# Dense value products: 64 tiles ahead of block 2's coefficients instead of 88, and two due slots moved

## The chip, the cores and the metric

One core of one Trainium2 chip. The metric is the device time of one execution in microseconds (us).

## What is computed

One layer of a decoder trunk on 512 prompt rows and 32 sample rows of width 2048, in f32. Attention and a gated spatial unit come first, then the PEER sub-layer: for each row, 8 heads choose 16 experts each out of 128 x 128 by product keys, so 128 slots a row.

```python
u = expert_u[idx]
act = jax.nn.gelu(jnp.einsum('thkd,td->thk', u, hb).astype(jnp.float32), approximate=False)
coef = (gate * act).astype(hb.dtype)
return jnp.einsum('thk,thkd->td', coef, expert_v[idx])
```

Residuals and a final RMSNorm follow. Only the last sum, over `expert_v`, is touched by the change.

## The kernel before, in words

The rows form five blocks: four of 128 prompt rows (0 to 3) and one of 32 sample rows, spread over 128 partitions. All of them are in one stream of slots (END = 544, line 2178 is one slot). In slot s GpSimd gathers one row of `expert_u` for each partition (line 2450, 128 x 8 KB = 1.05 MB, a ring of four buffers), VectorE multiplies and sums it, after each eight slots ACT does a GELU (L1408, due at the last slot of the eight) and VectorE multiplies the gates with it (L2080, at the slot after).

Every engine runs its own written order. A class `Side` holds little programs that yield a due slot; between two slots of the stream it issues what is due. The numbers are no times, they only set the order of instructions on each engine: a wait that is issued early holds back all that is behind it on that engine.

**The values.** For block 3 and the sample block (slots 384 to 543) the row of `expert_v` is gathered as well, LAG = 24 slots later, through another ring of four, and VectorE adds it (L2098). Blocks 0, 1 and 2 (DENSE = 3) do it as matrix products over the whole table: their coefficients are spread by one-hot products (L2069 on VectorE, L1427 on ACT, L1024 on TensorE, 32 quads for each block, block 2's due from slot 386.5 on, 0.4 slots apart), stored in `dense_coefs` in HBM (ACT, 2 MB each) and read back in chunks (`load_chunk`, SP queue, four tiles each, ring of three).

The table has 128 tiles of 128 experts. A tile's product (line 1032, in `tile_of_block`) takes a half of the columns (1024): two 512-column matmuls for each block, which the trace shows as four records. The sum for a half and a block fills two PSUM banks, so all three blocks of one half fit. The list TILES is the order on TensorE:

- the low pass, N_LOW = 128 tiles of the low half. The first EARLY_TILES, done ahead of block 2's one-hots, serve blocks 0 and 1 alone; the rest, behind the one-hots, serve all three;
- the high pass, again 128 tiles. The first EARLY_TILES are paired: the whole 1 MB of rows is loaded, the low half for block 2 (which missed it) and the high half for all three; the rest load 512 KB.

`t_tile` makes early tiles due from slot 291 on, 1.2 slots apart, the others at 401.3. `load_tile` runs six half-rows ahead (V_DENSE) on the SP queue; `load_chunk` takes 512 KB for early tiles and 768 KB for the others, and waits on that queue until the stores of the blocks that it needs have landed (`stage_stored`). The sorted list `loads` places the first chunks with block 2 behind the loads of the early tiles and of five more.

**The two due slots.** `reload` on ACT is due at T_LOW: it waits for the first N_LOW tiles, then copies the low sums of blocks 0 and 1 out of PSUM (L1451), whose banks the high pass needs (`low_free`). `end_high` on VectorE is due at T_HIGH: it waits for the last tile and for three reloads of `x_mid` into `x1_dense` (issued on SP when the last tile is used), then finishes blocks 0 to 2 (L2107, L2108, L2116, L2123). VectorE's order runs on to slot 575; the last adds (slots t up to 543) are at slot t + 24.

Of the kernel before, what the change touches and what calls it, by code (L numbers as in the profile page):

```python
# [123 lines left out]
CHUNKS = NKEY // JS  # L124
V_DENSE = 6
C_RING = 3
EARLY_TILES = 88
QUADS = P // 4
STAGE0 = R0 + RING * D
CB0 = HB0  # L130
# [3 lines left out]

TILES = [(0, i, (0, 1) if i < EARLY_TILES else (0, 1, 2)) for i in range(NKEY)]
N_LOW = len(TILES)
for _i in range(NKEY):
    if _i < EARLY_TILES:
        TILES.append((0, _i, (2,)))
    TILES.append((1, _i, (0, 1, 2)))  # L140
N_PAIRED = N_LOW + 2 * EARLY_TILES
assert EARLY_TILES % JS == 0 and N_LOW % 2 == 0 and V_DENSE % 2 == 0

# [107 lines left out]
def t_quad(b, q):  # L251
    return C_FROM[b] + 1.0 + C_STEP[b] * q


def t_tile(m):
    if m < EARLY_TILES:
        return t_quad(1, QUADS) + 3.0 + 1.2 * m
    return max(t_quad(1, QUADS) + 3.0 + 1.2 * EARLY_TILES, t_quad(2, QUADS) + 2.0)


T_LOW = 430
T_HIGH = 556
T_KEPT = 455
T_SAMPLE = 499

# [33 lines left out]
def trunk_step(nc, x_prompt, x_sample, cache_k, cache_v, c_prompt, c_sample, w_ada, b_ada, g_norm1, w_in,  # L299
# [3 lines left out]
    with ctx:  # L303
# [12 lines left out]
        def at(offset, *shape, rows=P):  # L316

            n = math.prod(shape)
            assert offset + n <= WORDS
            v = arena[0:rows, offset:offset + n]  # L320
            if len(shape) == 2:
                v = v.rearrange("p (a b) -> p a b", b=shape[1])
            if len(shape) == 3:
                v = v.rearrange("p (a b c) -> p a b c", b=shape[1], c=shape[2])
            return v
# [754 lines left out]
        def _(act):  # L1080
# [364 lines left out]
            def reload():  # L1445
                yield T_LOW
                act.wait_ge(u_done, 2 * SLOTS)
                act.wait_ge(tile_used, N_LOW)
                for b in range(2):
                    sums = ps[:, BANK[0, b]:BANK[0, b] + 2, :].rearrange("p a n -> p (a n)")  # L1450
                    A.copy(h2[b][:, 0:HALF], sums).then_inc(low_free, 1)  # L1451
                yield T_KEPT
                act.wait_ge(idx_ready, heads_of(2, PH))
                act.wait_ge(idx_ready, heads_of(3, PH))
                act.dma_start(gate2_kept, mod_dram[0, 5 * D:6 * D].partition_broadcast(P)).then_inc(kept_loaded, 16)
                act.dma_start(gfin_kept, g_final.partition_broadcast(P)).then_inc(kept_loaded, 16)
                yield T_SAMPLE
                act.wait_ge(gate_done, heads_of(SB, PH))
                for q in range(4):
                    r = slice(NS * q, NS * q + NS)  # L1460
                    act.dma_start(idx_rep[r, :], idx_all[0:NS, SB, r]).then_inc(slot_rep, 16)
                    act.dma_start(gate_rep[r, :], gate_all[0:NS, SB, r]).then_inc(slot_rep, 16)
                row = mod_dram[1, 5 * D:6 * D]
                act.dma_start(gate2_kept_s, bass.AP(row.tensor, row.offset, [[6 * D, DECB], [0, DECT], [1, D]])).then_inc(kept_s_loaded, 16)
# [4 lines left out]
            def square(b, i, junk):  # L1469
                c = (66 + b, (90, 91)[b == SB])[i] if b >= DENSE else 66 + b  # L1470
                cols = halves(b)[i] if b >= DENSE else slice(0, D)
                A.activation(junk, h2[b][0:ROWS[b], cols], ACT.Square, accum_out=stat[0:ROWS[b], c:c + 1]).then_inc(fin_sq[b // DENSE], 1)

            def root(b):
                act.wait_ge(fin_ms[b // DENSE], b % DENSE + 1)
                s1 = stat[0:ROWS[b], 66 + b:67 + b]
                A.activation(s1, s1, ACT.Sqrt).then_inc(fin_rt[b // DENSE], 1)
# [28 lines left out]
            def end_high():  # L1506
                for b in range(DENSE):
                    yield T_HIGH + b + 0.5
                    act.wait_ge(fin_x[0], 2 * (b + 1))
                    if b >= 2:  # L1510
                        act.wait_ge(fin_sq[0], b - 1)
                    square(b, 0, at(CB0 + D * (DENSE + b % 2), D))
                yield T_HIGH + 4.0
                for b in range(DENSE):
                    root(b)
                yield T_HIGH + 6.0
                for b in range(DENSE):
# [19 lines left out]
        def _(dv):  # L1537
# [562 lines left out]
            def end_block(b):  # L2100
                for half in range(2):
                    cols = slice(half * HALF, (half + 1) * HALF)
                    sums = ps[:, BANK[half, b]:BANK[half, b] + 2, :].rearrange("p a n -> p (a n)")
                    if half == 0 and b < 2:
                        sums = h2[b][:, cols]
                        dv.wait_ge(low_free, b + 1)
                    link(V.tensor_tensor(sums, sums, gate2_kept[:, cols], ALU.mult))  # L2107
                    V.tensor_tensor(h2[b][:, cols], x1_dense[b][:, cols], sums, ALU.add).then_inc(fin_x[0], 1)  # L2108

            def mean(b):  # L2110
                ms = stat[0:ROWS[b], 66 + b:67 + b]
                dv.wait_ge(fin_sq[b // DENSE], b + 1 if b < DENSE else 2 * (b - DENSE + 1))
                if b >= DENSE:
                    other = 91 if b == SB else 90
                    link(V.tensor_tensor(ms, ms, stat[0:ROWS[b], other:other + 1], ALU.add))
                V.tensor_scalar(ms, ms, 1.0 / D, EPS, ALU.mult, ALU.add).then_inc(fin_ms[b // DENSE], 1)  # L2116
# [32 lines left out]
            def end_high():  # L2149
                for b in range(DENSE):  # L2150
                    yield T_HIGH + b
                    if b == 0:
# [3 lines left out]
                    end_block(b)  # L2156
                yield T_HIGH + 3.5
                for b in range(DENSE):
                    mean(b)
                yield T_HIGH + 5.0  # L2160
                for b in range(DENSE):
# [346 lines left out]
```

## Time and profile before

| what | us |
|---|---|
| median of 3 runs | 3746.93 (3736.11 to 3747.65) |
| profiled execution, its own time | 3736.59 |
| its span | 3734.9 |
| TensorE, VectorE, ACT, GpSimd busy | 3060.1, 2350.5, 574.6, 1019.7 |
| DMA moved | 1351.61 MB, mean 362 GB/s |

Events of this change in the trace, by the records of each line: tile products start at 2061 us; block 2's one-hots lie from 2411.7 to 2508 us, with the products of nine early tiles between them; the first tile with three blocks starts at 2531 us; the low pass ends at 2739 us, the high pass at 3565 us; slot 384 starts at 2398 us, slot 408 at 2531.8, slot 432 at 2715.3 and slot 543 at 3625.7; add 528, which VectorE does in slot 552, starts at 3652 us. Busy time is of an engine, the DMA share is the mean over its 16 engines (records overlap a little, so 1.02 is full), and PEclk is the granted share of TensorE's clock.

### The profile page before, as it was taken

To read this page: it belongs to the slowest core of one execution; us is meant where nothing else is said; L and a number is where in the kernel's file an instruction comes from. 1 tells how busy PE (TensorE), PEld (TensorE's weight loads), DVE (VectorE), ACT (ScalarE), POOL (GpSimd) and SP (SyncE) were. 2 spreads that over 40 slices of the span, in tenths; PEclk is the share of its full clock that TensorE was granted. 3 is DMA by queue.
4 is the path that set the end of the run, shared out by engine and by line. 5 is a ranking of instruction groups with operands and counts; after the bars stand their busy time and mean duration, and the time that the engine had idled before them with its cause. 6 is when DMAs were issued, how large, how long until landed. Compare 5 with 4: busy or idle time off the path is not lost.

```text
span 3734.9 us, 28635 instructions
## 1 busy us (share of the span) xinstructions
PE 3060.1 (82%) x9975; PEld 1838.6 (49%) x9975; DVE 2350.5 (63%) x3568; ACT 574.6 (15%) x1367; POOL 1019.7 (27%) x779
## 2 busy tenths in 40 slices
PE   4999998869996567797885898768999999999910
PEld 1333443733332434433664555556776667777710
DVE  3110114889995864557778767877756676665688
ACT  1000111121110444411244000150000000000001
POOL 3000001234333421124322322324332222222263
PEclk8999999989998778888886999989999999999965
DMA  9999655989999699989888999989999999999996
GB/s 312 394 362 369 246 191 182 350 314 402 408 340 376 234 381 409 399 326 363 322 311 318 413 416 417 415 269 416 417 402 420 420 420 419 420 419 417 417 416 233
DMA packets 314609, 1351.61 MB, mean 362 GB/s; under 512 B 26345, under 2 KB 75497, under 8 KB 194809
## 3 DMA queue, kind: packets, MB, share of 16 engines
q0 software_dynamic: 106912, 749.72, 50.1%
q1 hardware_dynamic: 155002, 559.79, 38.7%
q10 hardware_dynamic: 52552, 40.27, 3.4%
q8 instruction: 80, 1.31, 0.1%
q14 instruction: 63, 0.52, 0.0%
HBM read 1309.89 MB, written 38.96 MB: 361 GB/s over the span
## 4 chain that ended last, share of the span: by engine, by line
PE 39%; DMA 36%; DVE 14%; issue 7%; ACT 3%; POOL 1%; SPq 0%; DVEq 0%; ACTq 0%; POOLq 0%
DMA arena<-in_expert_v_dram,arena 18%; PE ps L1032 10%; PE ps L628 7%; DMA arena<-in_expert_v_dram 5%; DVE arena L2178 5%; PE ps L787 4%; PE ps L837 4%; DMA arena<-in_cache_k_dram 3%; PE ps L719 3%; DMA arena<-in_expert_u_dram,arena 3%; PE ps L586 2%; DVE arena L2098 2%; DMA arena<-in_w_ada_dram 2%; DMA arena<-in_w_in_dram 2%; PE ps L616 2%
## 5 line engine op out<-in xcount | busy, mean ns | idle before, releaser
L2178 DVE CUSTOM_DVE_ANT_0 arena<-arena 128x2048 f32<-128x2048 f32 x544 | 1242.1, 2290 | 333.9 <-DMA arena<-in_expert_u_dram,arena 328.7
L1032 PE MATMUL ps<-arena 128*128 128x512 f32 x3072 | 1360.5, 603 | 108.8 <-DMA arena<-in_expert_v_dram 53.6
L2450 POOL DMA_INDIRECT arena<-in_expert_u_dram,arena x544 | 762.6, 1402 | 1713.8 <-DVE arena L2178 1520.3
L1032 PEld LDWEIGHTS ps<-arena 128*128 128x128 f32 x3072 | 942.9, 309 | 520.9 <-issue 173.4
L2098 DVE SCALAR_TENSOR_TENSOR arena<-arena 128x2048 f32<-128x2048 f32 x158 | 371.6, 2352 | 210.5 <-issue 200.6
L837 PE MATMUL ps<-arena 128*128 128x512 f32 x896 | 409.2, 610 | 0.4 <-DVE arena L2029 0.2
L2450 POOL DMA_INDIRECT arena<-in_expert_v_dram,arena x160 | 214.4, 1340 | 431.1 <-DVE arena L2098 387.5
L586 PE MATMUL ps<-arena 128*128 128x128 f32 (+3 forms) x954 | 159.6, 321 | 173.6 <-DMA arena<-in_cache_k_dram 51.0
L628 PE MATMUL ps<-arena 128*128 128x512 f32 x640 | 291.2, 609 | 9.3 <-DMA arena<-in_w_in_dram 9.3
L837 PEld LDWEIGHTS ps<-arena 128*128 128x128 f32 x896 | 169.5, 194 | 245.1 <-issue 236.9
L586 PEld LDWEIGHTS ps<-arena 128*128 128x128 f32 (+3 forms) x954 | 129.3, 170 | 240.2 <-issue 81.9
L787 PE MATMUL ps<-arena 128*128 128x288 f32 (+1 forms) x896 | 217.0, 404 | 3.3 <-DMA arena<-in_w_query_dram 2.4
L1024 PE MATMUL ps<-arena 128*128 128x128 f32 x768 | 135.2, 336 | 93.6 <-ACT arena L1427 93.5
L1408 ACT ACTIVATE arena<-arena 128x8 f32<-128x8 f32 x68 | 14.4, 211 | 1260.9 <-DVE arena L2178 1260.8
L628 PEld LDWEIGHTS ps<-arena 128*128 128x128 f32 x640 | 120.9, 194 | 175.3 <-issue 175.3
L787 PEld LDWEIGHTS ps<-arena 128*128 128x128 f32 x896 | 174.0, 196 | 41.8 <-issue 3.1
L1024 PEld LDWEIGHTS ps<-arena 128*128 128x128 f32 x768 | 122.1, 240 | 127.2 <-ACT arena L1427 111.0
L1090 ACT ACTIVATE arena<-ps 128x512 f32<-128x512 f32 (+5 forms) x255 | 127.7, 535 | 320.1 <-PE ps L586 308.2
L2069 DVE TENSOR_TENSOR arena<-arena 128x1024 f32<-128x1024 f32 x96 | 116.4, 1222 | 50.7 <-PE ps L1024 44.3
L1427 ACT ACTIVATE arena<-arena 128x128 f32<-128x128 f32 x384 | 122.4, 390 | 160.8 <-DVE arena L2069 160.2
L616 PE MATMUL ps<-arena 128*32 128x512 f32 x768 | 107.2, 670 | 47.1 <-DMA arena<-in_w_ada_dram 42.7
L1669 DVE TENSOR_TENSOR arena<-ps,arena 128x512 f32<-128x512 f32 x6 | 4.1, 690 | 220.9 <-PE ps L616 220.9
(246 smaller groups left out, 1749.2 us busy)
## 6 DMA issues: line engine op xcount, KB each, us to landing
arena<-in_w_ada_dram SPq DMA_DIRECT2D x96, 1024.0 KB, 10.7
arena<-in_expert_v_dram SPq DMA_DIRECT2D x88, 1024.0 KB
arena<-in_expert_v_dram SPq DMA_DIRECT2D x168, 512.0 KB
arena<-in_w_in_dram SPq DMA_DIRECT2D x80, 1024.0 KB, 8.8
arena<-in_w_query_dram SPq DMA_DIRECT2D x36, 1024.0 KB
arena<-in_w_out_dram SPq DMA_DIRECT2D x32, 1024.0 KB, 5.0
arena<-dense_coefs SPq DMA_DIRECT2D x42, 768.0 KB
dense_coefs<-arena ACTq DMA_DIRECT2D x12, 2048.0 KB, 18.4
```

What stands on the lines that cost most here:

```text
L586: ins = TT(ps[0:cols, bank, at_col:at_col + rows], src, ident[0:rows, 0:rows])
L616: ins = MM(ps[QUAD * j:QUAD * j + QUAD, 4, :], c_t[:, k, :], w[:, j, :], start=(k == 0), stop=(k == KD - 1))
L628: ins = MM(ps[:, banks[b], :], h_ta[:, 4 * q + k, b * P:(b + 1) * P], w[:, k, :], start=(q + k == 0), stop=(q + k == 6))
L787: ins = MM(ps[:, 2 + o, 0:n], w[:, k, o * P:(o + 1) * P], lhs[:, 4 * q + k, 0:n], start=(q + k == 0), stop=(q + k == 6))
L837: ins = MM(ps[:, b, :], lhs[:, 4 * q + k, cols_b(b)], w[:, k, :], start=(q + k == 0), stop=(q + k == 6))
L1024: ins = MM(ps[:, n % 2, i * P:(i + 1) * P], one_hot[n % 2][:, 1, i * P:(i + 1) * P], one_hot[n % 2][:, 0, i * P:(i + 1) * P], start=True, ...
L1032: ins = MM(ps[:, BANK[half, b] + c, :], weights, dense_v[m % V_DENSE][:, c * NC:(c + 1) * NC], start=(m == FIRST_TILE[half, b]), stop=(m = ...
L1090: turn_taken(A.activation(dst, src, func), key)
L1427: A.activation(hot, hot, ACT.Copy, scale=slot_t[:, 0, 4 * q + i:4 * q + i + 1]).then_inc(hot_scaled, 1)
L2098: V.scalar_tensor_tensor(out=acc, in0=value, scalar=scale, in1=acc, op0=ALU.mult, op1=ALU.add).then_inc(add_done, 1)
L2178: V.tensor_tensor_reduce(out=u_slot[s % RING], in0=u_slot[s % RING], in1=h2[b], scale=1.0, scalar=0.0, op0=ALU.mult, op1=ALU.add, accum_ou ...
L2450: nc.gpsimd.indirect_dma_start(out=slot, out_offset=None, in_=table, in_offset=bass.IndirectOffsetOnAxis(ap=idx, axis=0),).then_inc(loaded ...
```

## The change

EARLY_TILES goes from 88 to 64, T_LOW from 430 to 436, T_HIGH from 556 to 552.

```diff
-EARLY_TILES = 88
+EARLY_TILES = 64
...
-T_LOW = 430
-T_HIGH = 556
+T_LOW = 436
+T_HIGH = 552
 T_KEPT = 455
```

What follows from it in the order of the work: TILES has 320 entries, not 344. 64 low tiles and not 40 stand behind block 2's one-hots, with three blocks each; 64 tiles and not 88 are paired, and 64 and not 40 are high only. The number of products, tiles times blocks, is 768 either way. Early tiles are due up to slot 366.4 and not 395.2, so none lies between block 2's one-hots. Single loads go from 168 to 192, paired ones from 88 to 64; chunks of 512 KB from 22 to 16, and those of 768 KB from 42 to 48.

## Rows read from the trace of the kernel before

**Rows 1.** The page: span, busy time, bytes of HBM.
```profile
span 3734.9 us, 28635 instructions
...
PE 3060.1 (82%) x9975; PEld 1838.6 (49%) x9975; DVE 2350.5 (63%) x3568; ACT 574.6 (15%) x1367; POOL 1019.7 (27%) x779
...
HBM read 1309.89 MB, written 38.96 MB: 361 GB/s over the span
```

**Rows 2.** Busy time by stretch, all engines; the first line names the columns.
```profile
core 0: us, PE busy (x) PEld busy (x) DVE busy (x) ACT busy (x) POOL busy (x), PEclk, DMA share, GB/s
2333.00:2398.00 65.00, 50.43 (x105) 31.69 (x104) 52.83 (x106) 4.07 (x8) 18.24 (x17) 0.95 1.02 416
2398.00:2411.70 13.70, 12.69 (x27) 7.81 (x27) 12.61 (x23) 1.49 (x4) 7.42 (x4) 0.88 1.01 414
2411.70:2508.00 96.30, 69.86 (x320) 55.94 (x320) 76.29 (x102) 60.74 (x168) 16.61 (x14) 0.89 0.81 285
2508.00:2531.00 23.00, 0.00 (x0) 0.00 (x0) 19.10 (x42) 0.00 (x0) 12.10 (x8) 0.50 0.98 365
2718.00:2741.50 23.50, 23.50 (x57) 16.85 (x56) 0.00 (x0) 1.93 (x3) 0.94 (x1) 1.00 1.01 413
2741.50:2760.00 18.50, 18.50 (x45) 13.31 (x44) 18.19 (x20) 2.98 (x6) 9.76 (x6) 1.00 0.91 341
2760.00:3565.00 805.00, 796.49 (x1841) 565.09 (x1839) 525.71 (x666) 23.26 (x44) 226.20 (x194) 1.00 1.01 419
3600.00:3652.00 52.00, 0.00 (x0) 0.00 (x0) 48.79 (x32) 1.70 (x3) 36.16 (x18) 0.50 1.01 410
3652.00:3735.00 83.00, 6.55 (x8) 0.96 (x8) 66.88 (x47) 10.38 (x16) 24.99 (x13) 0.52 0.56 210
```

**Rows 3.** Same view, for the products of line 1032 alone.
```profile
2061.00:2333.00 272.00, 241.37 (x512) 156.27 (x512) 0.95 1.02 416
2531.00:2739.30 208.30, 208.25 (x480) 148.31 (x481) 0.99 1.02 417
2739.30:3565.00 825.70, 817.19 (x1889) 579.98 (x1887) 1.00 1.01 417
```

**Rows 4.** Same view, for line 2178 (the u slots) alone.
```profile
2531.40:2717.55 186.15, 57.89 (x52) 0.99 1.02 417
```

**Rows 5.** VectorE in order of time: start, us, instruction, near 3665 us.
```profile
3664.95 1.22 DVE L2107 TENSOR_TENSOR arena<-arena 128x1024 f32<-128x1024 f32 x1
```

**Rows 6.** Waits, 2718 to 2742 us: total, times, longest.
```profile
ACT arena L1451 <- PE ps L1032: 89.9, 1, 89.9
DVE arena L2080 <- ACT arena L1408: 24.0, 1, 24.0
```

**Rows 7.** DMA queues and issues: count, KB each, median us to landing.
```profile
arena<-in_expert_v_dram SPq DMA_DIRECT2D x88, 1024.0 KB
arena<-in_expert_v_dram SPq DMA_DIRECT2D x168, 512.0 KB
...
arena<-dense_coefs SPq DMA_DIRECT2D x42, 768.0 KB
...
arena<-dense_coefs SPq DMA_DIRECT2D x22, 512.0 KB
...
arena<-x_mid SPq DMA_DIRECT2D x3, 1024.0 KB, 13.6
```

**Rows 8.** TensorE in order of time within block 2's one-hots.
```profile
2414.34 1.16 PE L1024 MATMUL ps<-arena 128*128 128x128 f32 x8 [3.14 <-ACT arena L1427]
2415.33 3.72 PE L1032 MATMUL ps<-arena 128*128 128x512 f32 x8
...
2496.29 1.16 PE L1024 MATMUL ps<-arena 128*128 128x128 f32 x8 [1.47 <-ACT arena L1427]
2497.94 2.08 PE L1024 MATMUL ps<-arena 128*128 128x128 f32 x8 [0.49 <-ACT arena L1427]
```

**Rows 9.** Waits, 2411 to 2508 us.
```profile
DVE arena L2069 <- PE ps L1024: 19.4, 10, 3.5
```

## The prediction

> **What bounds the kernel now.** I read the page first. TensorE is busy 82% of the span and VectorE 63% [rows 1]; both are averages over stages with other limits, so the table by stage decides [rows 2]. Its stretches are cut at the events of this change. From 2333 to 2411.7 us the DMA engines move 414 to 416 GB/s while TensorE works on early tiles. From 2411.7 to 2508 us block 2's one-hots are built: the DMA falls to 285 GB/s and VectorE is busy 76.3 of 96.3 us. From 2508 to 2531 us TensorE does nothing: the coefficients go out and come back. From 2531 to 3565 us two things are full at once, TensorE (some 99%) and the DMA (417 to 419 GB/s [rows 2]); only 2741.5 to 2760 us falls to 341. After 3600 us TensorE is idle and VectorE carries the tail.
>
> Two rates run side by side in the late stretch. TensorE paces the tiles: 480 product records in 208.3 us, or 40 tiles of three blocks at 5.21 us each; after that 1889 records in 825.7 us, 0.437 us each [rows 3]. A tile times a block is 4 records. What the DMA has left goes to the gathers, and these pace VectorE: 25 slots (52 records, two for each slot) in 186.2 us, 7.45 us a slot [rows 4]. So the end is set by bytes moved plus time in which the DMA is not full. TensorE was done at 3565 us, and VectorE asks for its last sums only near 3665, where L2107 starts [rows 5].
>
> One wait links the two rates. ACT reaches the copy of the low sums (due at slot 430) and waits 89.9 us for TensorE; its next GELU stands behind it, and VectorE waits 24.0 us for that [rows 6]. The DMA stays at 413 GB/s in that stall, because eight gathers are in flight, and dips to 341 only right after it [rows 2].
>
> **Bytes.** The change takes 24 tiles of 0.524 MB out of the second read, 12.6 MB, and fetches six chunks at 768 KB and not 512 KB, 1.6 MB more (today's counts are 88, 168, 42 and 22 [rows 7]). Net 11.0 MB less, 26 us at 419 GB/s. Split by place: before the late stretch 12.6 + 3.1 = 15.7 MB go away; in it the tiles' bytes stay (40 + 2x88 + 40 and 64 + 2x64 + 64 half-MB rows are both 256) and the chunks add 4.7 MB.
>
> **Early stretch.** Today 64 early tiles are through at about 2333 us (512 records from 2061 us [rows 3]). Until then nothing changes. After it the SP queue stops: the first chunk of three blocks waits for block 2's stores, and every later tile stands behind it. Nobody waits for these loads yet, so the wait itself costs nothing. The gathers get the whole DMA, but VectorE has 52.8 us of work in the 65 us from 2333 to 2398 and 12.6 in the next 13.7 [rows 2]. At most 12.2 + 1.1 us can go there; I take 12, as VectorE needs no more than some 350 GB/s then. TensorE no longer finishes a tile before it turns block 2's slots: 2 us.
> In the one-hot stretch nine tiles (3.72 us each [rows 8]) lie between the quads. VectorE waits 19.4 us there for the one-hot products [rows 9]. Without tiles a wait remains wherever three quads fall into one slot. I take 6 us off, bounds 0 and 19.4. Store and reload (23 us) stay. So late products begin 12 + 2 + 6 = 20 us earlier, at 2511 us; bounds 5 and 33.
>
> **The clock speaks against this part.** With TensorE idle from 2508 to 2531 us the granted clock is 0.50 (1.2 GHz); in the one-hots, where tiles keep it busy, it is 0.89, and eight one-hot products take 1.16 us at the full clock and 2.08 us at the lower one [rows 2, 8]. After the change TensorE is idle for some 60 us ahead of the one-hots and has only them to do, so more of them run at 2.08 us; that is why I take 6 us and not 15. The Trainium skill ("TensorE: Matmul & The Clock Gate", What's actually happening) says that the clock follows how busy the array has been lately, and is half when it has been idle. By that rule all 32 quads start low and stay there, each visible wait is 0.9 us longer, and the sum would have near 0 here, not 6; the trace agrees with the rule at 2508 to 2531 us and leaves open whether one-hots alone raise the clock.
>
> **Low pass and the copy.** Behind the one-hots stand 64 low tiles of three blocks, not 40: 64 x 5.21 = 333.4 us, and 2.2 us until VectorE is released (2739.3 to 2741.5 us today). Today that is 210.5 us, so the low pass ends 125.1 us later after its start. VectorE meets the wait at slot 440 and not 432: slot 436 is past the GELU due at slot 431 (and the gate at 433), so the next one held back is that of slot 439. Eight slots more at 7.45 us: it arrives 186.2 + 59.6 = 245.8 us after the start, and stalls 335.6 - 245.8 = 90 us. The same sum for today gives 24.3 us, against the measured 24.0. What hid today's stall, the gathers in flight (8 x 1.05 MB), is used up after 8.4 MB / 0.28 = 30 us (0.28 MB/us is 417 GB/s less the 138 that tiles and chunks take at 5.21 us each tile). The DMA then runs some 60 us at 138 GB/s: 16.7 MB not moved, 40 us lost. I expect this to be the largest term.
>
> **After the stall.** Less is left to move: eight slots of both gathers, 16 x 1.05 = 16.8 MB; in tiles 24 pairs gone and 24 single tiles come, 12.6 MB; the rings are full where today 6.7 of 8.4 MB had landed, 1.7 MB. Together 31.1 MB, 74.1 us at 419.5 GB/s.
>
> **The copy at 552.** The last sums are asked for four slots earlier. TensorE ends at 2846.6 + 448 x 4 x 0.437 = 3628 us, and the three reloads of x_mid need 13.6 us more [rows 7]. VectorE is there at about 3652 + 31 = 3683 us. No wait, 41 us of room. The tail is VectorE's own work (48.8 of 52 us, then 66.9 of 83 [rows 2]), and a changed order of it moves nothing: 0, bounds -5 and +5.
>
> **Sum.** -20 + 125.1 - 74.1 + 0 = +31 us. Cross-check by the DMA alone: -26 for bytes, +40 for the stall, and some +12 for 60 us of early stretch at 330 to 350 GB/s: +26. I take the first, 3736.6 + 31 = 3768 us. The profiled run (3736.6) lies at the fast end of the three; against their median of 3746.9 the same +31 would be 3778, which the range covers. A measurement here can tell about 0.3%, 11 us, from no change.
>
> **Rivals.**
> *The waits go by the clock rule* (part of slower, 0.12): early gain 5 us and not 20, so 3783. For it the clock of 0.50 as soon as TensorE is idle; against it the 0.89 in the one-hots.
> *The early stretch gives more* (0.18, within 0.3%): VectorE gets all 33 us back, and refilled rings shorten the tail, where gathers still hold it by a few us, by some 7 more: +125.1 - 33 - 74.1 - 7 = +11, 3748. For it the idle time of 12 + 1 + 20 us [rows 2]; against it that the one-hots keep their own chain.
> *Bytes decide* (faster, 0.12): the stall is hidden, and the time falls with the bytes, -26, to 3711. Its place is the copy at slot 436: it holds if TensorE is through 64 low tiles within about 30 us after VectorE comes to slot 440. That needs tiles of (246 + 30) / 64 = 4.3 us or less, or slots of 9.2 us or more. For it: a stall of 24 us costs almost nothing today. Against it: 5.21 and 7.45 us, both steady.
> *The wait at 552 binds* (in the slower share, small): it needs TensorE 41 us later or VectorE 41 us earlier. That the change does not do what it says I leave out: the order is written out by constants.
>
> **Chances.** Forecast 0.58, clock 0.12, together slower 0.70; same 0.18; faster 0.12. The range is 3738 to 3795: down to the second rival with 10 us of the first bound, up to the clock rival on the median's base.
>
> **What would show it.** Read from HBM falls from 1309.9 [rows 1] to near 1299 MB. ACT's wait at L1451 grows from 89.9 to some 150 us, and VectorE's at L2080 from 24 to 90. The DMA shows a hole of some 60 us near 140 GB/s around 2790 to 2850 us, and TensorE stays full. The first three-block tile starts near 2511 us and the last product ends near 3628. L2107 starts without a wait for TensorE. I am wrong if VectorE's stall is under 50 us, if the DMA holds 400 GB/s through it, or if late products begin before 2495 us.

## The result and the profile after

The changed kernel takes 3770.04 us, the median of 7 runs (3765.05 to 3785.51), against 3746.93 us for 7 runs of the kernel before (3732.47 to 3756.05). The ratio is 1.0079, with a 95% interval of 1.006 to 1.0098: slower by 0.8%. The forecast was 3768 us.

The page of the changed kernel, answering to [rows 1]; 11.0 MB less are read:

```profile
span 3768.3 us, 28611 instructions
...
HBM read 1298.88 MB, written 38.96 MB: 355 GB/s over the span
```

Busy time by stretch in the changed kernel, answering to [rows 2]. The columns are those of the first line; after the five engines stand the granted clock, the DMA share and GB/s.

```profile
core 0: us, PE busy (x) PEld busy (x) DVE busy (x) ACT busy (x) POOL busy (x), PEclk, DMA share, GB/s
2333.00:2379.60 46.60, 0.00 (x0) 0.00 (x0) 44.20 (x89) 1.80 (x4) 22.38 (x14) 0.50 0.90 340
2393.00:2478.80 85.80, 53.21 (x242) 47.66 (x243) 71.91 (x98) 57.36 (x161) 16.51 (x14) 0.62 0.74 247
2483.00:2506.60 23.60, 0.00 (x0) 0.01 (x1) 19.69 (x42) 0.15 (x1) 12.67 (x8) 0.52 0.96 358
2506.60:2754.20 247.60, 247.58 (x572) 176.52 (x573) 172.33 (x205) 8.18 (x15) 77.06 (x69) 0.99 1.02 417
2754.20:2780.00 25.80, 25.80 (x62) 18.54 (x61) 0.00 (x0) 0.00 (x0) 0.95 (x1) 1.00 1.02 416
2780.00:2842.00 62.00, 62.00 (x146) 44.56 (x145) 0.00 (x0) 3.09 (x3) 0.00 (x0) 1.00 0.39 138
2842.00:2862.00 20.00, 20.00 (x48) 14.37 (x47) 19.39 (x30) 3.20 (x6) 9.36 (x6) 1.00 0.89 346
2862.00:3600.00 738.00, 727.88 (x1682) 517.38 (x1682) 487.46 (x613) 20.17 (x39) 191.28 (x181) 1.00 1.01 418
3650.00:3683.00 33.00, 0.00 (x0) 0.00 (x0) 28.91 (x16) 0.21 (x1) 20.97 (x10) 0.50 0.99 399
3683.00:3768.00 85.00, 7.24 (x8) 1.07 (x8) 66.86 (x47) 10.38 (x16) 23.30 (x13) 0.50 0.54 203
```

The two rows that matter begin at 2754.2 and 2780 us. VectorE is at 0.00 for 87.8 us. In the first 25.8 us of it the DMA still moves 416 GB/s, in the next 62 only 138, while TensorE is full throughout. In the kernel before, the same stall was 24.0 us long, and the 23.5 us of it in [rows 2] were at 413 GB/s. The part at 138 GB/s is the hole that the kernel before does not have: 279 GB/s are missing for 62 us, 17.3 MB or 41 us of transfers.

The same view for the products of line 1032 (low pass behind the one-hots, then high pass) and, in the second fence, for line 2178, answering to [rows 3, 4]:

```profile
2506.60:2838.60 332.00, 331.98 (x768) 237.16 (x769) 0.99 0.90 367
2838.60:3624.40 785.80, 775.66 (x1793) 551.24 (x1791) 1.00 1.01 416
```

```profile
2507.00:2692.50 185.50, 57.31 (x51) 0.99 1.02 417
```

The low pass behind the one-hots has 768 records in 332 us, where it had 480 in 208.3: the same pace. The slots keep their pace: from the start of slot 408 to that of slot 432 it is 183.5 us before and 183.4 after, 7.64 us a slot.

The waits of the changed kernel from 2750 to 2850 us (total, times, longest), and the one wait of VectorE for one-hot products between 2393 and 2500 us, answering to [rows 6, 9]:

```profile
ACT arena L1451 <- PE ps L1032: 151.2, 1, 151.2
DVE arena L2080 <- ACT arena L1408: 88.2, 1, 88.2
```

```profile
DVE arena L2069 <- PE ps L1024: 12.5, 8, 3.0
```

The DMA queues and issues of the changed kernel, answering to [rows 7]:

```profile
arena<-in_expert_v_dram SPq DMA_DIRECT2D x192, 512.0 KB, 12.5
...
arena<-in_expert_v_dram SPq DMA_DIRECT2D x64, 1024.0 KB, 11.1
...
arena<-dense_coefs SPq DMA_DIRECT2D x48, 768.0 KB, 8.6
...
arena<-dense_coefs SPq DMA_DIRECT2D x16, 512.0 KB, 17.4
```

VectorE in order of time where the final sums begin, answering to [rows 5]. L2107 follows the add without idle time, so it waits neither for TensorE nor for the reloads:

```profile
3675.93 9.82 DVE L2098 SCALAR_TENSOR_TENSOR arena<-arena 128x2048 f32<-128x2048 f32 x4
3685.67 1.22 DVE L2107 TENSOR_TENSOR arena<-arena 128x1024 f32<-128x1024 f32 x1
```

### The profile page after: what moved, and what is told of

It reads as the page before. It is cut to its first block, busy times and chain, and to the rows that moved or that the text cites. A ratio compares the mean times of both kernels' runs of the same rounds, so it can differ in the third digit from the quotient of the medians.

```text
span 3768.3 us, 28611 instructions
## 1 busy us (share of the span) xinstructions
PE 3067.9 (81%) x9975; PEld 1853.0 (49%) x9975; DVE 2350.0 (62%) x3568; ACT 573.8 (15%) x1367; POOL 987.8 (26%) x779
## 4 chain that ended last, share of the span: by engine, by line
PE 38%; DMA 34%; DVE 18%; issue 6%; ACT 3%; POOL 1%; SPq 0%; DVEq 0%; ACTq 0%; POOLq 0%
DMA arena<-in_expert_v_dram,arena 18%; PE ps L1032 9%; DVE arena L2178 7%; PE ps L628 7%; DMA arena<-in_expert_u_dram,arena 7%; PE ps L787 4%; PE ps L837 4%; DMA arena<-in_cache_k_dram 3%; PE ps L719 3%; PE ps L586 2%; DVE arena L2098 2%; DMA arena<-in_w_ada_dram 2%; DMA arena<-in_w_in_dram 2%; PE ps L616 2%; PE ps L1024 2%
## 5 line engine op out<-in xcount | busy, mean ns | idle before, releaser
L2450 POOL DMA_INDIRECT arena<-in_expert_u_dram,arena x544 | 746.9, 1373 | 1703.1 <-DVE arena L2178 1518.0
L2450 POOL DMA_INDIRECT arena<-in_expert_v_dram,arena x160 | 198.2, 1239 | 510.7 <-DVE arena L2098 456.8
L1024 PE MATMUL ps<-arena 128*128 128x128 f32 x768 | 148.9, 361 | 104.3 <-ACT arena L1427 104.2
## 6 DMA issues: line engine op xcount, KB each, us to landing
arena<-in_w_ada_dram SPq DMA_DIRECT2D x96, 1024.0 KB, 11.5
arena<-in_expert_v_dram SPq DMA_DIRECT2D x192, 512.0 KB, 12.5
```

What stands on the lines that cost most here:

```text
L1024: ins = MM(ps[:, n % 2, i * P:(i + 1) * P], one_hot[n % 2][:, 1, i * P:(i + 1) * P], one_hot[n % 2][:, 0, i * P:(i + 1) * P], start=True, ...
L2450: nc.gpsimd.indirect_dma_start(out=slot, out_offset=None, in_=table, in_offset=bass.IndirectOffsetOnAxis(ap=idx, axis=0),).then_inc(loaded ...
```

## The experiments

Two theories were at stake. **Mine**: the loss is the stall at the low-sum copy, and of that only the part that outlasts the gathers in flight. **Rivals**: TensorE, with 48 more tile-block products behind the one-hots, sets the end; or VectorE's wait counts in full; or the copy at 552 or the low clock carries a part. Every diff is against the changed kernel, and every ratio against the kernel before on the same chip.

### The copy at 452

```diff
-T_LOW = 436
+T_LOW = 452
```

> The changed kernel with the low-sum copy due at slot 452 and not 436; nothing else differs. Theory (the stall empties the DMA): ACT reaches the copy behind the GELU of slot 447, some 300 us after the first three-block tile, and the next GELU held back is needed at slot 456, some 357 us after it, while the low pass ends after 336 us. VectorE's wait of 88 us goes, the hole in the DMA too: 16.7 MB at 418 GB/s, 40 us, so about 3730 us, some 15 us under the kernel before. TensorE must not wait for the copy. Rival 1 (the end is set by TensorE, which carries 48 more tile-block products behind the one-hots): no change, 3770 us, and a wait of some 40 us for TensorE appears at the copy of slot 552. Rival 2 (VectorE's wait counts in full): -88 us, 3682 us.

Measured 3731.6 us, ratio 0.9962 (0.9946 to 0.9978). The same 64 early tiles are now faster than the kernel before. Waits, and a stretch that takes in the place of the old stall:

```profile
ACT arena L1451 <- PE ps L1032: 32.2, 1, 32.2
```

```profile
2760.00:2860.00 100.00, 100.00 (x235) 71.83 (x234) 70.95 (x92) 5.22 (x8) 32.32 (x27) 1.00 1.02 417
```

ACT waits 32.2 us at the copy, VectorE not at all for ACT, and the DMA stays at 417 GB/s. From 1.0079 to 0.9962 is 44 us, 40 were expected. TensorE has the same products in the same order in both, and L2107 follows without a wait (last product 3639 us, L2107 at 3659), so the first rival falls; VectorE's wait of 88.2 us gave back half its length, so the second falls too.

### The copy at 430

```diff
-T_LOW = 436
+T_LOW = 430
```

> The changed kernel with the copy at slot 430 as before the change: 64 early tiles alone with the old due slot. Theory: VectorE comes to the held-back GELU eight slots earlier and waits 336 - 186 = 150 us; the DMA runs some 120 us and not 60 near 138 GB/s, 16.7 MB more not moved, so +40 us, 3810 us. Rival 1 (TensorE sets the end): 3770 us. Rival 2 (the wait counts in full): +62 us, 3832 us.

Measured 3817.0 us, ratio 1.0187 (1.016 to 1.0213). Its waits and the stall in two stretches:

```profile
ACT arena L1451 <- PE ps L1032: 213.5, 1, 213.5
...
DVE arena L2080 <- ACT arena L1408: 147.3, 1, 147.3
```

```profile
2705.00:2735.00 30.00, 30.00 (x71) 21.59 (x70) 2.30 (x2) 0.00 (x0) 1.88 (x2) 1.00 1.01 416
2735.00:2855.00 120.00, 120.00 (x281) 86.16 (x280) 0.00 (x0) 1.62 (x2) 0.00 (x0) 1.00 0.38 134
```

147.3 us of wait, 120 us at 134 GB/s. By the ratios it is 40 us above the change (1.0187 less 1.0079, of 3744), as expected; by the medians 47. So 64 early tiles with the old due slot would have cost more than twice as much (1.9% and not 0.8%); moving the copy to 436 was a help, but too short a step.

### The copy at 444

```diff
-T_LOW = 436
+T_LOW = 444
```

> The changed kernel with the copy at slot 444. Theory (a stall costs only what outlasts the gathers in flight): VectorE comes to the held-back GELU of slot 447 some 305 us after the first three-block tile, the low pass is through after 336 us, so it waits about 30 us; the eight gathers in flight cover about that much. So the time is that of the copy at 452, 3732 us within 5, although VectorE still waits 30 us. Rival (every us of the wait counts, as from 150 to 88 us of wait it seemed to: 62 us of wait, some 40 us of time): 20 us above the copy at 452, 3752 us.

Measured 3739.2 us, ratio 0.9991 (0.9973 to 1.001). The waits from 2800 to 2860 us, and the main part of the stall:

```profile
ACT arena L1451 <- PE ps L1032: 92.9, 1, 92.9
...
DVE arena L1866 <- ACT arena L1217: 32.2, 1, 32.2
```

```profile
2819.20:2845.50 26.30, 26.30 (x63) 18.93 (x62) 0.00 (x0) 2.45 (x3) 0.00 (x0) 1.00 0.84 342
```

VectorE does wait, 32.2 us, but not where I expected it: the first instruction held back is L1866, the end of a gate, whose exponential on ACT is due at slot 445, behind the copy. The DMA's mean is 342 GB/s over these 26.3 us, a loss of 2 MB or 5 us, and nearly all of it falls at the end: 409 GB/s up to 2840 us, 145 in the last 6.5 us of the wait. So the gathers in flight cover some 26 us here too. Behind the wait the DMA is at 344 GB/s for 18.5 us more, another 1.3 MB or 3 us; together 8 us. The time is 7.6 us above the copy at 452 by the medians and 11 by the ratios, whose intervals just overlap. I had said within 5 us, so this missed; it lies nearer to the 8 us of the rows than to the rival's 20, which the times alone hardly exclude. The first 30 us of a stall cost little, and by the rows not nothing.

### Only the copy moved, 88 early tiles

```diff
-EARLY_TILES = 64
+EARLY_TILES = 88
...
-T_HIGH = 552
+T_HIGH = 556
```

> The kernel before (88 early tiles, final sums at 556) with only the low-sum copy moved from slot 430 to 436. Theory: the low pass ends 210 us after the first three-block tile and VectorE needs the held-back GELU only after 246 us, so its wait of 24 us goes to 0. But that wait was covered by the gathers in flight, only the dip to 341 GB/s after it goes: 1.4 MB, 3 us, so 3744 us, not to be told from no change. Rival (VectorE's wait counts in full): -24 us, 3723 us.

Measured 3740.7 us, ratio 0.9991 (0.9974 to 1.0008). VectorE's wait of 24.0 us is gone, ACT's is down from 89.9 to 28.0 us, and the dip to 341 GB/s is gone too (420 for the same 18.5 us after the copy). No change can be told, and a gain of 24 us is excluded: the interval allows at most 10. A stall of 24 us was covered but for a few us.

### 76 early tiles

```diff
-EARLY_TILES = 64
+EARLY_TILES = 76
```

> The changed kernel with 76 early tiles, half way back; copy at 436, final sums at 552. Theory: the low pass behind the one-hots has 52 tiles, 52 x 5.21 + 2.2 = 273 us, against 246 us for VectorE at slot 440: a wait of 27 us, covered. 5.5 MB less than before the change, -13 us, of which the early stretch gives some back: 3738 us (3732 to 3744), far from the middle of 3747 and 3770. Rival (the loss grows evenly with the tiles behind the one-hots): 3758 us.

Measured 3738.8 us, ratio 0.9994 (0.9975 to 1.0012). VectorE's wait at the copy is the computed one:

```profile
DVE arena L2080 <- ACT arena L1408: 27.1, 1, 27.1
```

Half of the tiles moved, none of the loss: with 88, 76 and 64 tiles the waits are 24.0, 27.1 and 88.2 us (the first with the copy at 430). The loss follows the wait and not the tiles.

With the copy at 444 on top (T_LOW = 444):

> 76 early tiles, copy at slot 444, final sums at 552. Theory: the wait of 27 us at the copy goes, but it was covered, so only some 3 us: 3736 us against 3739 with the copy at 436. Between 88 and 64 tiles without a stall, so also between 3741 and 3732. Rival (a covered wait still costs VectorE its time): 20 us or more below 3739.

Measured 3736.4 us, ratio 0.9983 (0.9966 to 1.0). This is 0.0011 below the copy at 436, too little to tell, and the rival's 20 us are excluded.

### The final sums

```diff
-T_HIGH = 552
+T_HIGH = 556
```

> The changed kernel with the final sums due at slot 556 again. Theory: the tail is VectorE's own work and TensorE is done 60 us before it is asked, so 0 (within 5 us), 3770 us; the two waits for gathers at the very end, 4.1 and 1.3 us at 3733 and 3744 us, may shrink by some 2 us. Rival: the move to 552 carries part of the loss, and going back brings 10 us or more.

Measured 3777.4 us, ratio 1.0101 (1.0069 to 1.0132), against 1.0079 (1.006 to 1.0098). No gain from going back; whether it costs a few us stays open, since the intervals overlap. Then, without the stall, T_LOW = 452 and T_HIGH = 560:

> 64 early tiles, copy at slot 452, final sums at 560 and not 552. Without the stall VectorE comes to slot 552 only 6 us after the last product and its reloads, so there is little room there. Theory (the tail is VectorE's own work): the place of the final sums moves nothing, 3732 us within 5, no wait for TensorE in either. Rival (552 was late enough only by luck, its waits for gathers of 7 us ahead of the sums are lost time): 7 us better or worse.

Measured 3727.7 us, ratio 0.9964 (0.9944 to 0.9984), beside 0.9962 with 552. Eight slots move nothing that can be told.

### Early tiles between the one-hots

```diff
-        return t_quad(1, QUADS) + 3.0 + 1.2 * m
+        return t_quad(1, QUADS) + 3.0 + 1.7 * m
```

> The changed kernel with early tiles due 1.7 and not 1.2 slots apart, so that eight of the 64 lie between block 2's one-hots; the number of reads and products is the same. Theory on the early stretch: tiles between the quads keep the clock up there (mean near 0.9, and not 0.6) but stand in the way of the one-hot products: VectorE waits near 20 us for these and not 12.5, and the first three-block tile starts some 5 us later, counted from slot 384. The end moves by about 5 us, less than one look can tell. Rival (the low clock is the cost, and the tiles are free): the wait stays at 12 us or falls, and the one-hot stretch is not longer than 86 us.

One run, 3780.3 us. VectorE's wait for one-hot products, and the one-hot stretch:

```profile
DVE arena L2069 <- PE ps L1024: 24.9, 10, 4.2
```

```profile
2391.00:2489.30 98.30, 71.10 (x311) 53.86 (x309) 72.71 (x99) 58.32 (x161) 15.22 (x14) 0.84 0.78 258
```

The clock is 0.84 and not 0.62 as in the changed kernel, and VectorE waits 24.9 us and not 12.5. From slot 384 to the first three-block tile it takes 137.8 us (2378.2 to 2516.0) and not 126.3 (2380.3 to 2506.6): 11.5 us, where I had said 5. Some of it was won ahead of slot 384: counted from the first tile it is 458.6 and 452.0 us, 6.6 more. The slower clock is the smaller evil here; in this one run the tiles in the way of the one-hots cost more than it does.

### 48 early tiles

```diff
-EARLY_TILES = 64
+EARLY_TILES = 48
...
-T_LOW = 436
+T_LOW = 468
 T_HIGH = 552
-T_KEPT = 455
+T_KEPT = 468
```

> The changed kernel with 48 early tiles, the copy at slot 468 (and the two loads due at 455 at 468 too); final sums at 552. A look at where TensorE becomes the bound. Theory: no stall at the copy (low pass 80 x 5.21 = 417 us, VectorE at slot 472 after some 480 us), 18 MB less than before the change. But 672 tile-block products from about 2496 us end at 3671 us, the reloads land at 3685 us, and VectorE comes to slot 552 near 3640 us: a wait of some 45 us there, so about 3768 us. Rival (bytes alone decide once the stall is gone): no wait at slot 552, and some 3715 us.

One run, 3765.6 us. The waits that tell:

```profile
DVE arena L2107 <- DMA arena<-x_mid: 78.8, 1, 78.8
...
PE ps L1032 <- ACT arena L1451: 25.3, 1, 25.3
```

TensorE's last products, and the reloads behind them, now hold VectorE for 78.8 us. The time came out as expected, the parts less so: VectorE comes to slot 552 at 3604 us, not 3640, the first three-block tile starts at 2485 us, not 2496, and TensorE waits 25.3 us for a copy that is now due too late. That the last product ends at 3673 us, with 3671 expected, is two misses that cancel. This is the rival of TensorE as the bound, and here it is true: with 80 tiles behind the one-hots the final sums would have to move as well.

### A version ahead of both

```diff
-EARLY_TILES = 64
+EARLY_TILES = 56
...
-T_LOW = 436
-T_HIGH = 552
-T_KEPT = 455
+T_LOW = 456
+T_HIGH = 564
+T_KEPT = 456
```

> 56 early tiles, copy at slot 456 (and the two loads due at 455 at 456), final sums at 564. Theory: with no stall the bytes pay, 3.7 MB less than with 64 early tiles, -9 us, of which the longer hole in the early stretch (eight tiles, some 27 us at 350 and not 417 GB/s) takes 4.5 back: 3727 us. Low pass 72 x 5.21 + 2.2 = 377 us against some 417 for VectorE at slot 464, so no stall at the copy; last product near 3645 us, reloads 3659, VectorE at slot 564 near 3670, so no wait there. Rival (fewer early tiles give nothing more, TensorE begins to bind): 3732 us or more, with a wait at the final sums.

Measured 3725.2 us, ratio 0.9959 (0.9942 to 0.9975). Its only wait at the copy is ACT's:

```profile
ACT arena L1451 <- PE ps L1032: 9.9, 1, 9.9
```

The last product ends at 3641 us and L2107 starts at 3668, with room. It is the fastest median of the study, but cannot be told from 64 early tiles with the copy at 452 (0.9962, and 0.9964 with the final sums at 560). Both are ahead of the kernel before and of the change.

## Why the prediction was right, point by point

The difference of the two profiled spans is 3768.3 - 3734.9 = 33.4 us, the sum was 31. Its terms, with starts and ends read from the two traces:

| term | forecast | measured |
|---|---|---|
| already there at the first tile, where nothing has changed (2061.2 and 2054.6 us) | 0 | -6.6 |
| early stretch and one-hots, to the first three-block tile (2531.1 and 2506.6 us) | -20 | -17.9 |
| to the release of VectorE (2741.8 and 2842.5 us) | +125.1 | +125.2 |
| from there to the end (993.1 and 925.8 us) | -74.1 | -67.3 |

The mechanism was right: the stall, its length and what covers it. That the sum comes within 2 us of the measured difference is luck in part. 6.6 us were already there before anything had changed, and the last term was 6.8 us too hopeful; the two cancel.

- **Early stretch.** From slot 304 to 384 it is 302.7 us and not 313.2, 10.5 gained where I took 12, with the DMA at 340 GB/s (I had said some 350). The one-hots take 85.8 us from first to last and not 91.4, 5.6 gained where I took 6. The trace of the kernel before has eight tiles between the first and the last one-hot product (64 records), and not the nine that I counted; the 6 us do not hang on it.
- **The clock.** The row that spoke against the change was right about the clock: 0.50 while TensorE is idle, 0.62 in the one-hots, not 0.89. By this much the trace agrees with the Trainium skill ("TensorE: Matmul & The Clock Gate", What's actually happening). My reading of it, that all 32 quads would stay at the lower level and the gain be near 0, was not borne out. Of 13 groups of eight one-hot products that stand by themselves in the trace, six took 1.16 us and seven 1.88 to 2.08 us, so the clock did rise in between. And VectorE's wait for one-hot products fell from 19.4 to 12.5 us; that the tiles were out of the way is borne out by the one run with tiles put back, 24.9 us.
- **Low pass and stall.** This is the term that decides the sign. 335.9 us from the first tile to VectorE's release where 335.6 were worked out; a wait of 88.2 where 90 were; ACT's wait 151.2 where I said some 150. The 2 us are in the pace of the slots: 7.45 us divides the time to the end of slot 432 by 25 slots, while their starts lie 7.64 us apart. The cover lasted 25.8 us and not 30, and after it the DMA ran at a mean of 138 GB/s, the computed rate (126 once the last gathers were through, from 2790 us on). The copies at 430, 444 and 452 show that it is this wait, and how much of it, that is paid.
- **After the stall.** I was 7 us too hopeful. The bytes were right (HBM read fell by 11.01 MB), the rate too (418 GB/s). What I left out is the tail. Slot 528 comes at 3539.9 us before and at 3558.3 after, and from there to the end it is 195.0 and 210.0 us. The tiles go on for 25 us after slot 528 before and for 66 after, to 3624 us, and take their share of the DMA from the gathers. The runs that differ from the change only in the due slot of the copy bear this out:

| copy at | stall of VectorE, us | tiles go on after slot 528, us | slot 528 to the end, us |
|---|---|---|---|
| 430 | 147.3 | 5.7 | 197.0 |
| 436 (the change) | 88.2 | 66.1 | 210.0 |
| 444 | 32.2 | 121.4 | 228.3 |
| 452 | none | 130.1 | 230.9 |

This is also a part of why a stall costs less than its length: from the first three-block tile to slot 528 the copy at 452 is 65.5 us ahead of the change, and in the tail it gives 20.9 of them back, since the tiles still have to be moved.

- **The copy at 552.** Nothing in the trace waits on it, as forecast (last product at 3624 us, L2107 at 3686); the 3628 us in my sum belongs to the end of the low pass, 2844.4 us, and not to 2846.6 as written, which gives 3630. The runs show no gain in moving it back.
- **Base.** The median moved by 23.1 us and the ratio says 30 (22 to 37). My number, on the base of the profiled run, was 2 us from the median. On the base of the median, 3778, it would have been 8 over it. Since the profiled run of the kernel before lay 10 us under the median of its kernel, while that of the change is its median, the match to 2 us in the absolute time is luck as well; 31 against the ratio's 30 is the fair comparison.

The rival "bytes decide" was the right mechanism for another kernel: as soon as the copy is due late enough, 64 tiles give 0.9962. That is 14 us and not the 26 of the rival: by my cross-check the bytes give 26 and the early stretch, where the DMA is not full, takes some 12 back; no run separates the two. I had named its place, the copy, and put its condition on the speed of tiles and slots. The simpler way to meet it was the due slot itself.

## What to carry to other kernels

Where one engine's in-order program holds a wait for another's long pass, work out when both get there: here (tiles x 5.21 us) against (slots x 7.45 us) gave the stall within 3 us. Such a stall costs only a few us as long as the transfers in flight cover it (some 26 us here), and then it costs the share of the DMA that nobody fills; on a kernel whose end is set by bytes, that share is its price, not the wait of the engine. When work is moved behind such a point, move the point as far as the work: 24 tiles of 5.21 us are 17 slots, and the change gave it 6.

## What the runs showed of the hardware

- Eight gathers of 1.05 MB in flight beside a stream of tiles kept the DMA at 416 GB/s for 25.8 us after the last engine that asks for them had stopped, and at 413 for 23.5 us in the kernel before. When they ran out, the rate fell to 120 to 126 GB/s within 5 to 10 us, and behind the stall it took some 20 us at 341 to 346 GB/s to be full again.
- One-hot products with no tiles between them, TensorE busy 53 of 85.8 us, were granted a mean clock of 0.62 (0.84 with eight tiles between them, 0.89 in the kernel before), and still VectorE waited less for them: 12.5 us, against 24.9 and 19.4.
- Medians of the same kernel before were 3744 to 3747 us in every set, with single runs from 3726.6 to 3762.3; one run tells a wait, but not a difference of 10 us.
